# A two-layer decoder trunk on one core: the second tile of x by halves ahead of the routing, the last expert pairs by halves, the last norm by half tiles

## What was changed

The second tile's addition to `xt` (`mixed`) becomes two halves of 512 columns, each with its own wait; its transposes (`turn_mixed`) are taken by halves, the first ahead of the first tile's `quarter_logits`. The unread products around the routing go from 3, 2, 2, 11, 4 to 1, 2, 2, 18, 8. In the last two pairs of both layers pair 7's hidden transpose goes between the halves of down 6, pair 7's down by halves goes ahead of scatter 6, and pairs 6 and 7 are summed in the same four banks (`last_0` to `last_3`), so that VectorE adds four half tiles instead of eight. Pair 7 has y, transposed hidden and selection tiles of its own, and its y is in the banks of gate and up. VectorE's additions of pair 5 go around pair 7's hidden product, and ScalarE and TensorE read the count of extra passes ahead of down 6. After the second layer, the squares are summed by half tiles on ScalarE, added on VectorE in two small operations, and the result is scaled by half tiles and stored in three transfers, two by SyncE and one by ScalarE.

```diff
     FILLS += [f"rows{_p + 1}_{_b}" for _b in range(2)] if FETCHED <= _p + 1 < PAIRS else []
-FILLS += [f"scatter{_p}_{i}" for _p in (PAIRS - 2, PAIRS - 1) for i in range(4)]
+FILLS += [f"last_{i}" for i in range(4)]
 FILL_INDEX = {name: i for i, name in enumerate(FILLS)}
...
+    y_hi_last, _ = place("y_hi_last", [P, D_MODEL], F32R, gates_at)
+    y_lo_last, _ = place("y_lo_last", [P, D_MODEL], F32R, gates_at + 4096)
     sel, _ = place("sel", [P, TILES, EXPERTS, CAP], F32, gates_at + 16384)
...
     selT, _ = place("selT", [P, TILES, P], F32R)
-    th, _ = place("th", [P, 2, WIDTH])
+    th, th_at = place("th", [P, 2, WIDTH])
     quarters, _ = place("quarters", [P, SEQ], F32, cursor[0])
+    hidT_last, _ = place("hidT_last", [P, 2, P], F32, th_at)
+    selT_last, _ = place("selT_last", [P, TILES, P], F32R, cursor[0])
     hid, _ = place("hid", [P, 2, WIDTH])
...
+        Y_LAST = ps[:, 0:2, :].rearrange("p b n -> p (b n)")
         HT, SELT = ps[:, 7, 0:256], ps[:, 7, 256:512]
...
         x_back = [sem(f"x_back{i}") for i in range(DEPTH)]
+        stat_summed = sem("stat_summed")
         out_ready, waits_carried = sem("out_ready"), sem("waits_carried")
...
         def fill_bank(name):
+            if name == "last_3":
+                return ps[:, 2, :]
             return ps[:, 4 + FILL_INDEX[name] % FILL_BANKS, :]
...
                 elif v == 13:
-                    sp.wait_ge(mix_full, layer + 1)
+                    sp.wait_ge(mix_full, 2 * (layer + 1))
                 elif v == 16:
...
                     alone(sp, x_used, sp.snap(earlier + EXTRA_PASSES * PAIRS + 1))
-            for t in range(TILES):
-                sp.wait_ge(out_ready, t + 1)
-                sp.dma_start(out[t * P:(t + 1) * P, :], hn[:, t, :]).then_inc(out_stored, 16)
-            sp.wait_ge(out_stored, 16 * TILES)
+            sp.wait_ge(out_ready, 2)
+            sp.dma_start(out[0:P, :], hn[:, 0, :]).then_inc(out_stored, 16)
+            sp.wait_ge(out_ready, 4)
+            sp.dma_start(out[P:SEQ, 512:1024], hn[:, 1, 512:1024]).then_inc(out_stored, 16)
+            sp.wait_ge(out_stored, 16 * 3)
...
                 for t in range(TILES):
-                    act.wait_ge(x_mixed, layer * TILES + t + 1)
+                    act.wait_ge(x_mixed, 3 * layer + (1, 3)[t])
                     act.activation(sq_dump[:, t, :], xt[:, t, :], ACT.Square,
...
                         act.activation(y_hi[:, 0:512], Y[:, 0:512], ACT.Copy).then_inc(y_hi_ready, 1)
+                        if p == PAIRS - 2:
+                            act.wait_ge(ht_full, (r + 1) * PAIRS)
+                            act.activation(hidT_last[:, :, :], HT, ACT.Copy).then_inc(hidT_ready, 1)
                         act.wait_ge(d_used, r * PAIRS + p + 1)
...
                         turned(p - 1)
+                        if p == PAIRS - 1:
+                            more = extra_passes(act, layer)
                         high_y(p - 1)
-                    more = extra_passes(act, layer)
-                    turned(PAIRS - 1)
-                    high_y(PAIRS - 1)
+                    act.wait_ge(y_half_full, (r + 1) * PAIRS)
+                    act.activation(y_hi_last[:, 0:512], Y_LAST[:, 0:512], ACT.Copy).then_inc(y_hi_ready, 1)
+                    act.wait_ge(selt_full, (r + 1) * PAIRS)
+                    act.activation(selT_last[:, :, :], SELT, ACT.Copy).then_inc(selT_ready, 1)
+                    act.wait_ge(d_used, (r + 1) * PAIRS)
+                    act.activation(y_hi_last[:, 512:1024], Y_LAST[:, 512:1024], ACT.Copy).then_inc(y_hi_ready, 1)
                     return more
...
-                squares(final=(layer + 1) * N_FILLS - 1)
+                if layer < DEPTH - 1:
+                    squares(final=(layer + 1) * N_FILLS - 1)
+            for i in range(4):
+                n, t = divmod(i, 2)
+                cols = slice(n * 512, (n + 1) * 512)
+                act.wait_ge(fills_taken, DEPTH * N_FILLS - 3 + i)
+                act.activation(hn[:, t, cols], xt[:, t, cols], ACT.Square,
+                               accum_out=stat[:, 8 + i:9 + i]).then_inc(squares_ready, 1)
+            act.wait_ge(out_ready, 3)
+            act.dma_start(out[P:SEQ, 0:512], hn[:, 1, 0:512]).then_inc(out_stored, 16)
...
-                norm_rstd(layer * 2 + 2)
+                if layer < DEPTH - 1:
+                    norm_rstd(layer * 2 + 2)
+            pool.wait_ge(stat_summed, 2)
+            rsqrt(stat[:, 4:6], stat[:, 2:4], const("minus_half")[:, 0:2]).then_inc(rstd_ready, 1)
...
-                def mixed(t, acc):
-                    dve.wait_ge((mix_half_full, mix_full)[t], layer + 1)
-                    dve.tensor_tensor(xt[:, t, :], xt[:, t, :], acc, ALU.add).then_inc(x_mixed, 1)
+                def mixed(t, cols, full_):
+                    dve.wait_ge(*full_)
+                    dve.tensor_tensor(xt[:, t, cols], xt[:, t, cols], (SC, TR)[t][:, cols],
+                                      ALU.add).then_inc(x_mixed, 1)
...
-                mixed(0, SC)
+                mixed(0, slice(0, D_MODEL), (mix_half_full, layer + 1))
                 router_input(0)
...
                 low_x(0)
-                mixed(1, TR)
+                mixed(1, slice(0, 512), (mix_full, 2 * layer + 1))
+                mixed(1, slice(512, 1024), (mix_full, 2 * layer + 2))
                 router_input(2)
...
-                    def scattered(p):
+                    def scattered(p, groups):
                         if p == 0:
                             dve.wait_ge(rows_stored, 16 + 16 * TILES * (layer + 1))
-                        for i in range(4):
+                        for i in groups:
                             n, t = divmod(i, 2)
...
                         if p >= 2:
-                            scattered(p - 2)
+                            scattered(p - 2, range(2 if p == PAIRS - 1 else 4))
                         if p == 1:
...
                             hidden(p)
+                        if p == PAIRS - 1:
+                            scattered(p - 2, (2, 3))
                         if p >= 1:
...
                     more = extra_passes(dve, layer)
-                    scattered(PAIRS - 2)
-                    low_y(PAIRS - 1)
-                    scattered(PAIRS - 1)
+                    for i in range(4):
+                        n, t = divmod(i, 2)
+                        cols = slice(n * 512, (n + 1) * 512)
+                        if i < 2:
+                            half = slice(i * 512, (i + 1) * 512)
+                            dve.wait_ge(y_hi_ready, 2 * (r + 1) * PAIRS - 1 + i)
+                            dve.tensor_tensor(y_lo_last[:, half], Y_LAST[:, half], y_hi_last[:, half].bitcast(F32),
+                                              ALU.subtract).then_inc(y_ready, 1)
+                        bank_ = filled(f"last_{i}")
+                        dve.tensor_tensor(xt[:, t, cols], xt[:, t, cols], bank_, ALU.add).then_inc(fills_taken, 1)
                     return more
...
+            dve.wait_ge(squares_ready, 2 * TILES * DEPTH + 4)
+            dve.tensor_tensor(stat[:, 0:2], stat[:, 8:10], stat[:, 10:12], ALU.add).then_inc(stat_summed, 1)
+            dve.wait_ge(stat_summed, 1)
+            dve.tensor_scalar(stat[:, 2:4], stat[:, 0:2], 1.0 / D_MODEL, EPS, ALU.mult,
+                              ALU.add).then_inc(stat_summed, 1)
             dve.wait_ge(rstd_ready, 2 * DEPTH + 1)
...
             for t in range(TILES):
-                ins = dve.scalar_tensor_tensor(out=hn[:, t, :], in0=xt[:, t, :], scalar=stat[:, 4 + t:5 + t],
-                                               in1=gfin[:, :], op0=ALU.mult, op1=ALU.mult)
-                ins.then_inc(out_ready, 1)
+                for n in range(2):
+                    cols = slice(n * 512, (n + 1) * 512)
+                    dve.scalar_tensor_tensor(out=hn[:, t, cols], in0=xt[:, t, cols], scalar=stat[:, 4 + t:5 + t],
+                                             in1=gfin[:, cols], op0=ALU.mult, op1=ALU.mult).then_inc(out_ready, 1)
...
-                def project_out(i, t):
+                def project_out(i, t, done=None):
                     u = MIX.index(f"out{i}")
...
                                           at(w, k, slice(n * 512, (n + 1) * 512)), (i, k) == (0, 0), (i, k) == (3, 1))
+                        if done is not None:
+                            ins.then_inc(done, 1)
                     return ins
-                def turn_mixed(t):
-                    pe.wait_ge(x_mixed, layer * TILES + t + 1)
-                    for h in range(2):
+                def turn_mixed(t, halves):
+                    for h in halves:
+                        pe.wait_ge(x_mixed, 3 * layer + t + 1 + t * h)
                         b = bank(f"moe_norm{2 * t + h}")
...
                 project_out(2, 1).then_inc(out_used, 1)
-                turn_mixed(0)
-                project_out(3, 1).then_inc(mix_full, 1)
+                turn_mixed(0, (0, 1))
```

(44 more changed lines are left out.)

## The computation

```python
for l in range(2):
    h = rmsnorm(x, g_mix[l])
    x = x + hybrid_mixer(h, ...)          # ends with merged @ w_out (1024 x 1024)
    h = rmsnorm(x, g_ffn[l])
    x = x + hierarchical_moe(h, ...)      # 16 experts, below
return rmsnorm(x, g_final)

def rmsnorm(x, g):
    return x * rsqrt(mean(x * x, -1) + EPS) * g

def hierarchical_moe(t, ...):             # t: 256 x 1024
    group_logits = t @ w_group_router + b_group_router          # 4 groups
    g_top = argmax(group_logits); p_group = softmax(group_logits)[g_top]
    expert_logits = (t @ w_expert_router + b_expert_router)     # 4 experts a group
    top_logit, top_i = top_k(expert_logits[g_top], 2)
    combine = one_hot(g_top * 4 + top_i) * (p_group * softmax(top_logit))
    hid = silu(t @ w_gate[e]) * (t @ w_up[e])                   # 256 wide, each expert e
    return sum over e of (hid * combine[:, e]) @ w_down[e]
```

## Where the time went without the edit

| | |
|---|---|
| times of three runs | 755.87, 761.03, 760.52 us (median 760.52) |
| the profiled execution | 754.65 us, span 752.8 us |
| TensorE busy | 728.3 us, 97% of the span |
| VectorE, ScalarE, GpSimd busy | 55%, 36%, 22% |
| chain that ended last | TensorE 82%, VectorE 8%, GpSimd 5%, ScalarE 2%, DMA 2% |
| granted clock of TensorE, 251 to 260 us (first layer's routing and gather) | 1.00 |
| granted clock, 618 to 621, 621 to 624, 624 to 627, 627 to 630 us (second layer's) | 1.00, 0.72, 0.71, 1.00 |
| TensorE busy, 725 to 735 us and 735 to 745 us | 9.86 of 10 us, 7.54 of 10 us |
| DMA, 375 to 384 us (start of the second layer) | 0 to 8 GB/s |

### One profiled run, no edit

The page is one execution under the profiler, slowest core; times in us unless marked ns, Lnnn a source line. Parts: engine busy times, 40 slices in busy tenths (PEclk is TensorE's granted clock), DMA queues, the critical chain, the costliest instruction groups (busy, mean ns, idle before and its releaser), DMA issues.

```text
span 752.8 us, 11701 instructions
## 1 busy us (share of the span) xinstructions
PE 728.3 (97%) x4960; PEld 557.7 (74%) x4960; DVE 411.5 (55%) x572; ACT 271.5 (36%) x371; POOL 164.4 (22%) x109
## 2 busy tenths in 40 slices
PE   8999999999999899999999999999999999999994
PEld 6998999999998643444489999989999876344441
DVE  4677456665465723443575745756554855253345
ACT  3565544545433111111247355455353420111122
POOL 2984694000020010000000448900000101000000
PEclk9999999999999999999999999999999999999997
DMA  8736675334398889999426467543436897899941
GB/s 330 298 116 209 192 252 179 113 116 150 127 389 304 354 298 387 421 421 420 162 73 251 149 205 236 200 159 113 148 132 244 315 406 293 306 421 419 422 191 57
DMA packets 30670, 187.78 MB, mean 249 GB/s; under 512 B 4052, under 2 KB 4632, under 8 KB 10008
## 3 DMA queue, kind: packets, MB, share of 16 engines
q1 hardware_dynamic: 24768, 173.03, 59.9%
q10 hardware_dynamic: 4120, 7.68, 3.1%
q0 software_dynamic: 1728, 6.29, 2.3%
HBM read 180.36 MB, written 3.15 MB: 244 GB/s over the span
## 4 chain that ended last, share of the span: by engine, by line
PE 82%; DVE 8%; POOL 5%; ACT 2%; DMA 2%; issue 1%; DVEq 0%; POOLq 0%; SPq 0%; ACTq 0%
PE ps L1754 15%; PE ps L1360 14%; PE ps L1362 13%; PE ps L1361 13%; PE ps L1795 8%; PE ps L1590 3%; DVE w_lo L863 2%; PE ps L1476 2%; PE ps L1810 2%; PE ps L1775 2%; PE ps L1811 2%; PE ps L1599 1%; POOL full_turns L780 1%; PE ps L1725 1%; POOL tables L781 1%; DMA pos_i<-positions 1%
## 5 line engine op out<-in xcount | busy, mean ns | idle before, releaser
L863 DVE TENSOR_TENSOR w_lo<-raw,w_hi 128x2048 fp32r<-128x2048 f32 x68 | 154.9, 2284 | 75.9 <-ACT w_hi L486 75.5
L1360 PE MATMUL ps<-hT_hi,w_lo 128*128 128x256 f32 x640 | 184.4, 288 | 0.0
L1361 PE MATMUL ps<-hT_lo,w_hi 128*128 128x256 f32 x640 | 181.0, 283 | 0.0
L1362 PE MATMUL ps<-hT_hi,w_hi 128*128 128x256 f32 x640 | 181.0, 283 | 0.0
L486 ACT ACTIVATE w_hi<-raw 128x2048 fp32r<-128x2048 f32 x68 | 121.0, 1785 | 165.2 <-PE ps L1362 153.4
L1360 PEld LDWEIGHTS ps<-hT_hi,w_lo 128*128 128x128 f32 x640 | 122.1, 191 | 3.5 <-issue 3.1
L1361 PEld LDWEIGHTS ps<-hT_lo,w_hi 128*128 128x128 f32 x640 | 122.2, 191 | 0.2
L1362 PEld LDWEIGHTS ps<-hT_hi,w_hi 128*128 128x128 f32 x640 | 122.2, 191 | 0.0
L1754 PE MATMUL ps<-ring,xg 128*64 128x512 f32 x512 | 112.7, 593 | 0.0
L1754 PEld LDWEIGHTS ps<-ring,xg 128*64 128x64 f32 x512 | 36.4, 137 | 71.1 <-issue 70.8
L1259 DVE TENSOR_TENSOR xt<-xt,ps 128x512 f32<-128x512 f32 x64 | 39.7, 681 | 78.0 <-PE ps L1811 77.5
(11 more groups left out here) (263 smaller groups left out, 1258.0 us busy)
## 6 DMA issues: line engine op xcount, KB each, us to landing
ring<-moe_weights SPq DMA_DIRECT2D x96, 1024.0 KB, 12.8
raw<-mix_weights SPq DMA_DIRECT2D x64, 1024.0 KB, 5.0
x_rows<-xt ACTq DMA_DIRECT2D x4, 512.0 KB
raw<-mix_weights SPq DMA_DIRECT2D x4, 384.0 KB, 4.6
cst<-constants ACTq DMA_DIRECT2D x1, 1083.0 KB, 5.9
xt<-x SPq DMA_DIRECT2D x2, 512.0 KB, 4.6
raw<-mix_weights SPq DMA_DIRECT2D x2, 512.0 KB, 9.9
out<-hn SPq DMA_DIRECT2D x2, 512.0 KB, 2.7
```

What stands on the lines that cost most here:

```text
L863: dve.tensor_tensor(lo[:, 0:width], raw[:, u % RAW_SLOTS, 0:width], hi[:, 0:width].bitcast(F32), ALU.subtract).then_inc(split_lo, 1)
L1360: pe.matmul(out_, lhs[1], rhs[0], start=start, stop=False, **kw)
L1361: pe.matmul(out_, lhs[0], rhs[1], start=False, stop=False, **kw)
L1362: return pe.matmul(out_, lhs[0], rhs[0], start=False, stop=stop, **kw)
```

## Timing with the edit

The kernel now needs 0.81% less time.

The kernel after takes 749.34 us (median of 18 runs, 748.4 to 755.6), the kernel before 755.85 us in 18 runs (754.1 to 764.52). The ratio is 0.9919, with a 95% interval of 0.9899 to 0.994: 0.8% faster, about 6.1 us. The profiled execution has a span of 747.2 us, against 752.8 us before. Both kernels scatter by several microseconds from execution to execution, and so a difference is put to one part of the change only where the stages of the traces show it too.

The account below looks back on a forecast made before the run. The prediction took chains hopping between TensorE and VectorE, not TensorE's work, as the bound. Savings of 1.4 + 1.0 + 4.0 + 0.8 = 7.2 us turn 760.5 into 753.3 us, range 748 to 758.5.

Parts of the forecast that it names:

- the routing: Routing and gather of both layers: 1.4 us from the second tile's halves plus 1.0 us from the filler keeping the clock up.
- the last pairs: End of each layer: last addition near 742.3 instead of 744.35 us, 2.0 us a layer, 4.0 us in all.
- the filler: Second layer's gather, 5.37 us at clock 0.72: at full clock about 4.0, 1.4 us back if filler holds it; 1.0 counted.
- Halves of the second tile: Routing chain: first VectorE gain starts about 1.2 us earlier, last product ends near 615.2; net 0.7 us a layer, 1.4 in all.
- eight unread products instead of four: Ahead of each layer's gather: the additional filler may hold the gather up by 0.1 to 0.2 us.
- TensorE's reads of the pass count: Ahead of down 6: named with denser filler and pair 7's copies as delaying TensorE's stream, kernel then 762 us; slower chance 0.04.
- The layer boundary: Between the layers: the weights are long there, since DMA was idle; no cost counted.
- The last norm: After the second layer: last addition to scaling 2.2 instead of 2.7 us, with stores 0.8 us in all.
- the stores: End of the kernel: half transfers save about 0.3 us.

## Looking back

### Why the prediction was right in the total and wrong in its split

The forecast was 753.3 us, 7.2 us faster than a kernel that was then known at 760.5 us; measured were 749.34 against 755.85 us, 6.5 us by the medians and 6.1 us by the ratio of 0.9919. The likeliest of the three outcomes forecast, within 1%, is the one that came. The time itself is 4.0 us below the forecast, mostly because the median of three runs put the kernel before at 760.52 us and that of 18 runs at 755.85 us. The split was wrong: 2.4 us were forecast for the routing and 4.8 us for the last pairs and the norm, and the weights are nearly the other way round. Two misses offset each other, and that was luck: the last pairs gave 1.0 us of the 4.0 forecast, and the filler about 3.2 us (0.8 to 5.6 by its interval) where 1.0 was forecast.

**The main cause is the routing part, and in it the clock.** With the second tile by halves and the denser filler alone, the rest as before, the kernel had a ratio of 0.9925; with the last pairs and the norm alone it had 0.9988, with an interval across 1. In the two profiled executions the stages of the routing and the gather hold 2.9 of the 5.5 us: 0.8 us for the routing of each layer, 1.3 us for the second layer's gather. In the routing part two things are at work:

- Halves of the second tile, forecast at 0.7 us a layer: right. From the first tile's addition to the selection matrix both layers took 16.0 us before and 15.2 us in each of the seven kernels with the halves; with the filler alone it stayed at 16.0. The transposes of the first half and one of VectorE's two gains run beside other work. It was feared that eight unread products instead of four would delay the gather; from the selection matrix to the first hidden product the first layer took 14.27 us before and 14.28 after, so they didn't.
- The denser filler (the products around the ranking of the experts that nobody reads, 18 and 8 instead of 11 and 4), counted at 1.0 us: right in kind, too small. It alone, which computes nothing that is read and shortens no chain, made the kernel faster by a ratio of 0.9958 (interval 0.9926 to 0.9989), 3.2 us by the ratio. Before, TensorE stood idle for 1.5 us ahead of the ranking and 0.5 us ahead of the gather, then the granted clock read 0.50, the lower level of 1.2 GHz, and the second layer's 32 gather products took 5.37 us; after, the idle time ahead of the ranking is 0.3 us, the clock reads 1.00, 2.4 GHz, and they take 3.84 us. Of the ten gathers profiled with 18 and 8 full products none met the low clock; of the ten with 11 and 4, or with narrow products in place of the added ones, four did, in three of five traces. The Trainium skill (TensorE: Matmul & The Clock Gate, section Loop structure matters more than you think) says that whether products stay at the higher clock is decided by the order of the work, back to back on the good side and behind waits on the bad; the traces agree in the main, with 5.37 us behind the waits against 3.84 us without. But the same waits (1.48 and 0.49 us) stood ahead of the first layer's gather before, and it stayed at 1.00: they make the low clock likely, not certain.

**The size was missed because the forecast priced one low gather, that of the profiled execution.** Such a gather costs 1.1 to 1.5 us in a trace, and the filler gave 3.2. The mean granted clock of the executions tells why. It read 0.995 or more, as in the traces without the low clock, in 37 of 48 executions of the four kernels with 18 and 8 products (the change itself, the routing part alone, the filler alone, and the change with TensorE's reads of the pass count put back). It did so in 1 of 69 of the kernel before and in 7 of 40 of the four others with 11 and 4 full products. Beside each other on one chip, the filler alone read it in 8 of 10 executions and the kernel before in 1 of 19. A fifth kernel with 18 and 8 products, and a narrow one more, read it in 2 of 10, but its trace has the low clock at the layer boundary and not at the gathers. The kernel before has a median of 0.991, and one low stretch makes 0.993: about two stretches in most executions, by my estimate from these readings, where the trace had one. The clock isn't the whole scatter: executions of the kernel before at 755.6 and at 758.9 us both read 0.991, and what lies between them stays open.

**The step that failed is the one on the last pairs**, 2.0 us a layer. It placed the last addition 2.0 us earlier because four additions instead of eight follow and the split of y overlaps TensorE's work. Measured from pair 6's hidden transpose to the last addition are 0.54 us in the first layer (17.39 to 16.85) and 0.42 us in the second (17.10 to 16.68). The overlap came; but with VectorE's additions out of the way TensorE's own stream became the limit, and I had sized it too short:

- TensorE's reads of the pass count, which the change moves ahead of down 6, left it idle for 0.72 and 0.53 us. They had been named as a risk, with nothing in the sum for them. With the reads put back behind down 6 the idle time was gone, the ends of the layers were 0.76 and 0.59 us shorter, and the kernel took 749.4 us at a ratio of 0.9893, which by its interval isn't apart from the 0.9919 of the change as it is. Even so the two stretches were only 1.3 and 1.0 us shorter than before, not 2.0.
- Every change of work costs a little on TensorE: the first product of each scatter took 0.43 us on the chain, the others 0.23; two transposes took 0.37. The order by halves has more such changes. With the reads out of the way TensorE was busy for 8.00 of 8 us from 358 to 366 us, so that what was missing there is work and no wait.
- In the second half VectorE adds the first bank ahead of y's low half, which starts at 736.49 us though its high half was there at 735.83. That is small: the first layer's chain has 0.08 us of idle time there.

**The layer boundary was taken for free** on the ground that DMA was idle and the weights would be there. The weights were, and yet it wasn't always free. In five of the seven profiled kernels with the last pairs by halves TensorE stood idle for 2.1 to 2.5 us at the first layer's end, and the end of the first layer was then longer than before the change (30.2 to 31.6 against 29.7 us). In all five a transfer of the instruction queue had begun there, and the next product started 2.5 us behind its beginning (2.48 to 2.49 us). In the other two, the kernel after among them, that transfer began 8 to 9 us earlier and there was no idle time. That TensorE waited for its code is inferred from this; no run tested it by itself. Before the change a transfer began at 373.7 us, but the first tile was added up only at 375.97 us, and the transposes started at 376.15: so VectorE hid all but a few tenths of a microsecond. What decides whether the transfer comes early stays open: a kernel with as many instructions as after had the idle time, and so had one with the full filler and two instructions more. That it differs from execution to execution is likely from the spread of the times (749.3 to 758.89 us for the latter), and wasn't shown. It is a likely reason why the last pairs and the norm alone gained nothing that could be measured: their trace has 2.14 us of this idle time.

**The last norm**, forecast at 0.5 us to the scaling and 0.3 us at the stores: the first was 0.72 us (2.74 to 2.02), as three of four squares are done early and two small additions on VectorE cost 0.37 us in all. The second had the wrong sign. Scaling in four pieces took 2.74 instead of 2.48 us, and from its start to the end of the span went 5.9 instead of 5.7 us: half transfers didn't bring the end closer.

### What to carry to other kernels

Ahead of a stretch of TensorE work that sits on the critical path, look at the granted clock and at the idle time before it, not only at the chain: products that nobody reads gave about half of the gain here (0.9958 of 0.9919, with wide intervals). Look at the clock of all executions and not of the profiled one alone, which may be one of the better ones. When a change takes a slower engine off the chain, size the next engine's stream piece by piece, with its restarts and its register reads, before counting the gain. Keep register reads behind queued products rather than where the queue has run dry, and look for a transfer of the instruction queue where an engine stands idle as it jumps over a block.

### What the runs showed of the hardware that I had not expected

- At a branch between layers TensorE stood idle for 2.14 to 2.52 us in five traces, and each time the next product came 2.5 us behind the beginning of a packet of the instruction queue. Before the change the same delay was nearly hidden, as VectorE was later.
- The low clock came three times in one execution with the thin filler (both gathers and the layer boundary), and behind the idle 2.15 us at the boundary of another it made twelve transposes take 2.82 instead of 1.53 us.
- Products that nobody reads raised the mean granted clock: 0.995 or more in eight of ten executions with them alone, in one of 19 of the kernel before beside them.
- Two register reads on TensorE cost 0.5 to 0.7 us where its queue was empty, and nothing in the trace where eight products were queued.
- Single low splits of VectorE took 3.2 to 3.4 us instead of 2.28, at places that differ from trace to trace; one of them more on the chain went with 0.7 us more in its layer.
